# Reordering the compressed-block preparation of a two-layer hybrid decoder trunk

**Profiler page.** The page is one execution under the profiler, slowest core; times in us unless marked ns, Lnnn a source line. Parts: engine busy times, 40 slices in busy tenths (PEclk is TensorE's granted clock), DMA queues, the critical chain, the costliest instruction groups (busy, mean ns, idle before and its releaser), DMA issues.

```text
span 2168.2 us, 49711 instructions
## 1 busy us (share of the span) xinstructions
PE 2129.0 (98%) x14494; PEld 1827.8 (84%) x14494; DVE 1245.9 (57%) x2409; ACT 1191.3 (55%) x2285; POOL 1716.5 (79%) x1316
## 2 busy tenths in 40 slices
PE   7999999999999999999999999999999999999999
PEld 6777789999888888888877777899988888888887
DVE  6655548975666555423347564489666665554334
ACT  5455754555555554555555556655555555445565
POOL 6766768898888888888887676788888888888887
PEclk9999999999999999999999999999999999999999
DMA  7433434555544454565564343455554444545555
GB/s 269 153 132 119 164 125 166 179 181 170 167 163 166 162 168 165 170 209 193 189 244 145 127 135 128 150 175 182 174 174 164 164 164 165 169 168 194 188 192 174
DMA packets 100823, 367.88 MB, mean 170 GB/s; under 512 B 11520, under 2 KB 12032, under 8 KB 100480
## 3 DMA queue, kind: packets, MB, share of 16 engines
q1 hardware_dynamic: 97344, 354.46, 48.9%
q10 hardware_dynamic: 3392, 12.35, 1.5%
HBM read 365.72 MB, written 1.05 MB: 169 GB/s over the span
## 4 chain that ended last, share of the span: by engine, by line
PE 93%; issue 2%; ACT 2%; DVE 1%; POOL 1%; POOLq 0%; ACTq 0%; DVEq 0%
PE acc L1103 11%; PE acc L1192 11%; PE acc L1194 11%; PE acc L1193 11%; PE acc L861 6%; PE acc L863 6%; PE acc L862 6%; PE acc L1093 5%; PE acc L1095 5%; PE acc L1094 5%; PE acc L1102 5%; PE aux L1151 4%; PE aux L823 2%; POOL w_lo L463 1%; PE aux L968 1%
## 5 line engine op out<-in xcount | busy, mean ns | idle before, releaser
L463 POOL TENSOR_TENSOR w_lo<-raw,w_hi 128x512 fp32r<-128x512 f32 x1312 | 1716.3, 1320 | 442.1 <-ACT w_hi L494 328.7
L494 ACT ACTIVATE w_hi<-raw 128x512 fp32r<-128x512 f32 x1348 | 844.2, 629 | 684.5 <-PE acc L863 193.3
L1192 PE MATMUL acc<-w_hi,eg 128*128 128x512 f32 x1024 | 406.2, 397 | 0.0
L1194 PE MATMUL acc<-w_hi,eg 128*128 128x512 f32 x1024 | 399.6, 390 | 0.0
L1193 PE MATMUL acc<-w_lo,eg 128*128 128x512 f32 x1024 | 398.7, 389 | 0.0
L1103 PE MATMUL acc<-h_rows,w_hi 128*128 128x512 f32 x1024 | 362.5, 398 | 0.0
L1760 DVE TENSOR_TENSOR eg<-big,eg 128x256 fp32r<-128x256 f32 x256 | 169.3, 661 | 239.1 <-ACT eg L715 232.8
L1093 PE MATMUL acc<-h_rows,w_hi 128*128 128x256 f32 x1024 | 290.9, 284 | 2.1 <-POOL w_lo L463 1.1
L1094 PE MATMUL acc<-h_rows,w_hi 128*128 128x256 f32 x1024 | 289.8, 283 | 0.0
L1095 PE MATMUL acc<-h_rows,w_lo 128*128 128x256 f32 x1024 | 289.7, 283 | 0.0
L1102 PE MATMUL acc<-h_rows,w_lo 128*128 128x256 f32 x896 | 249.5, 278 | 0.0
(11 more groups left out here) (239 smaller groups left out, 2860.1 us busy)
## 6 DMA issues: line engine op xcount, KB each, us to landing
raw<-stream_dram SPq DMA_DIRECT2D x674, 512.0 KB, 3.3
big<-parb_dram ACTq DMA_DIRECT2D x2, 2128.0 KB, 9.6
big<-mem_dram ACTq DMA_DIRECT2D x3, 1024.0 KB, 5.3
big<-pm_dram ACTq DMA_DIRECT2D x2, 768.0 KB, 15.0
X<-x_dram ACTq DMA_DIRECT2D x1, 1024.0 KB, 7.1
out_dram<-X SPq DMA_DIRECT2D x2, 512.0 KB, 2.9
big<-parr_dram ACTq DMA_DIRECT2D x2, 448.0 KB, 11.4
big<-lnrow_dram ACTq DMA_DIRECT2D x2, 256.0 KB, 12.0
```

What stands on the lines that cost most here:

```text
L463: nc.gpsimd.tensor_tensor(w_lo[:, k % SLOTS, :], raw[:, k // PER_CHUNK, k % PER_CHUNK, :], w_hi[:, k % SLOTS, :].bitcast(F32), ALU.subtrac ...
L494: nc.scalar.activation(w_hi[:, k % SLOTS, :], raw[:, (k // PER_CHUNK) % RAW, k % PER_CHUNK, :], ACT.Copy).then_inc(hi_ready, 1)
L1192: pe_.matmul(dst, eg[:, q % 2, 0, ts], w_hi[:, slot, :], start=start, stop=False)
L1194: ins = pe_.matmul(dst, eg[:, q % 2, 1, ts], w_hi[:, slot, :], start=False, stop=stop)
```

**Starting point.**

- median of 3 runs: 2168.68 us (2168.07 to 2169.99)
- the profiled execution's own time: 2169.99 us
- its span: 2168.2 us
- TensorE (PE) busy: 2129.0 us, 98%
- GpSimd (POOL) busy: 1716.5 us, 79%
- VectorE (DVE) busy: 1245.9 us, 57%
- ScalarE (ACT) busy: 1191.3 us, 55%
- chain that ended last: PE 93%; issue 2%; ACT 2%; DVE 1%; POOL 1%

**Computes.**

```python
def nsa_attention(q, kv, gate_logits, q_norm, k_norm, cmp_pe, cmp_w1, cmp_w2):
    # kv: (B,S,6,G,dk) = [k_cmp, v_cmp, k_slc, v_slc, k_win, v_win]; S=256, G=2, dk=64
    q = rms_norm(q, q_norm)
    n_cmp = (S - L_CMP) // D_CMP + 1                 # 15 blocks of 32 tokens, 16 apart
    cmp_idx = np.arange(n_cmp)[:, None] * D_CMP + np.arange(L_CMP)[None, :]
    kv_raw = jnp.moveaxis(kv[:, :, 0:2], 2, 0)
    blocks = kv_raw[:, :, cmp_idx] + cmp_pe[:, None, None, :, None, :]
    hid = jax.nn.gelu(jnp.einsum('cbnlgd,clde->cbnge', blocks, cmp_w1))
    comp = jnp.einsum('cbnge,ced->cbngd', hid, cmp_w2)
    k_c = rms_norm(comp[0], k_norm[0]); v_c = comp[1]
    k_s = rms_norm(kv[:, :, 2], k_norm[1]); k_w = rms_norm(kv[:, :, 4], k_norm[2])
    ...                                              # compressed, selected and window attention
```

**Modification.** On VectorE, the read of the projection `z_kv1` is moved ahead of the duplication `rawd` and of all squares, so that these follow it. The eight adds that built the blocks from the transposed bank, 64 partitions each, are replaced by four copies out of the banks into a new region `KV2` (the upper 64 partitions shifted by one token) and eight adds on all 128 partitions, and all of it now stands behind the normalizations of keys and queries and the statistics of the gating branch. On TensorE the transposes `raw_T` move from the middle of the 16 pieces to behind the gate product `zg_p`, three pieces stand between the transposes of keys and of queries, and three later groups of pieces are one piece shorter each. On ScalarE the piece roundings are grouped differently around the square roots.

```diff
+        KV2 = region("KV2", 4 * S, 4, S)
 # ScalarE
                 root(ssh[:, 0:8], "mk_mean", "mk_sqrt")
-                hi(24)
+                hi(29)
+
                 root(ssh, "qk_mean", "qk_sqrt")
-                hi(5)
                 a.wait_pieces(LAST["z_sgu"])
...
                 root(mvr[:, :, 1], "ln_mean", "ln_sqrt")
-                hi(1)
+                hi(4)
                 a.wait_filled("hid_p")
...
-                hi(4)
+                hi(3)
                 a.wait("kc_mean")
                 a.step(nc.scalar.activation(ssk[0:32], ssk[0:32], ACT.Sqrt), "kc_sqrt")
-                hi(1)
-                hi(8, True)
+                hi(7, True)
 # TensorE
                     transposes(f"mk_T{i}", [mk[:, t, h * XD:(h + 1) * XD] for h in (2 * i, 2 * i + 1) for t in range(T)])
-                take(8)
-                e.wait("rawd_ready")
-                for i in range(2):
-                    transposes(f"raw_T{i}", [rawd[:, t, cg, :, :] for cg in (2 * i, 2 * i + 1) for t in range(T)])
-                take(8)
+                take(16)
...
                 fill(ins, "zg_p")
+                e.wait("rawd_ready")
+                for i in range(2):
+                    transposes(f"raw_T{i}", [rawd[:, t, cg, :, :] for cg in (2 * i, 2 * i + 1) for t in range(T)])
                 e.wait("knd_ready")
                 for br in range(2):
                     transposes(f"kn_T{br}", [knd[:, t, br, g, :, :] for g in range(KVG) for t in range(T)])
+                take(3)
                 e.wait("qn_ready")
...
                 fill(ins, "zg")
-                take(4)
+                take(3)
...
                 fill(pe_.matmul(bank("cmp_v")[:, 0:DK], hid_rep, w2[:, 1, :], start=True, stop=True), "cmp_v")
-                take(4)
+                take(3)
...
                 transposes("kc_T", [kcd[0:32]], waited=True)
-                take(3)
+                take(2)
 # VectorE
+                read_block("z_kv1", [(t, 0, 256, zkf[:, t, COL:768]) for t in range(T)]
+                           + [(t, 256, COL, zp[:, t, :]) for t in range(T)])
                 for t in range(T):
                     src = zkv[:, t, 0:2, :].rearrange("p c (g d) -> p (c g) d", g=2).unsqueeze(2).broadcast_to((P, 4, 2, DK))
                     d.step(V.tensor_copy(rawd[:, t], src), "rawd_ready" if t else None)
...
                 for br in range(2):
-                    if br:
-                        read_block("z_kv1", [(t, 0, 256, zkf[:, t, COL:768]) for t in range(T)]
-                                   + [(t, 256, COL, zp[:, t, :]) for t in range(T)])
                     kk = zkv[:, :, 2 + 2 * br, :].rearrange("p t (g c) -> p t g c", g=2)
...
                 mean(ssh, DK, "qk_mean")
-                for c in range(2):
-                    use = f"raw_T{c}"
-                    d.wait_filled(use)
-                    rows = bank(use).rearrange("p (g n l r) -> p g l n r", g=KVG, l=8, r=2)
-                    for lh in range(2):
-                        for r in range(2):
-                            ps = slice(r * DK, (r + 1) * DK)
-                            lp = slice(8 * lh, 8 * lh + 8)
-                            ins = V.tensor_tensor(blk[ps, c, lp, :, 0:N_CMP].rearrange("p l g n -> p g l n"),
-                                                  rows[ps, :, :, lh:lh + N_CMP, r],
-                                                  pe[ps, c, lp].unsqueeze(1).unsqueeze(3).broadcast_to((DK, KVG, 8, N_CMP)), ALU.add)
...
                 d.wait("qk_sqrt")
                 d.step(V.reciprocal(ssh, ssh))
...
                 d.step(V.tensor_scalar(mvr[:, :, 1], mvr[:, :, 1], 1.0, EPS, ALU.mult, ALU.add), "ln_mean")
+                for i in range(2):
+                    use = f"raw_T{i}"
+                    d.wait_filled(use)
+                    v = bank(use).rearrange("p (c s) -> p c s", c=2)
+                    d.step(V.tensor_copy(KV2[0:DK, 2 * i:2 * i + 2, :], v[0:DK]))
+                    d.step(V.tensor_copy(KV2[DK:P, 2 * i:2 * i + 2, 0:S - 1], v[DK:P, :, 1:S]), drains=use)
+                k2 = KV2.rearrange("p c (n l r) -> p l c n r", l=8, r=2)
+                for c in range(2):
+                    for lh in range(2):
+                        for g in range(KVG):
+                            src = k2[:, :, 2 * c + g, lh:lh + N_CMP, 0]
+                            add = pe[:, c, 8 * lh:8 * lh + 8].unsqueeze(2).broadcast_to((P, 8, N_CMP))
+                            d.step(V.tensor_tensor(blk[:, c, 8 * lh:8 * lh + 8, g, 0:N_CMP], src, add, ALU.add),
+                                   "blk_ready" if c and lh and g else None)
                 for br in range(2):
                     use = f"kn_T{br}"
```

**Effect.** Change in run time: +0.68%.

| | before | after |
|---|---|---|
| median of 4 runs, us | 2168.6 (2168.07 to 2169.99) | 2183.73 (2183.04 to 2184.79) |
| ratio, 95% interval | | 1.0068 [1.0053, 1.0085] |
| span of the profiled execution, us | 2168.2 | 2182.4 |
| TensorE (PE) busy, us | 2129.0 | 2133.3 |
| VectorE (DVE) busy, us | 1245.9 | 1246.9 |

The changed kernel is 0.7% slower, 15.1 us, some 7.5 us in each of two layers. The busy times hardly moved: what was added is waiting, and TensorE time at a lower clock.

What follows compares the result with a forecast made beforehand. TensorE, busy 98% of the span, was taken to bound the kernel. Later key transposes (+0.4 us) and new wait at the block product (about 0.7) gave +1.1 us a layer, +2.2 in all: 2170.9 us, range 2167.3 to 2175.5.

Steps and rivals of the forecast that it cites:

- TensorE bounds the kernel, and at most 3.8 us of stop can be won.: TensorE, busy 98% of the span, stops 1.89 us per layer ahead of the key transposes; two layers bound the gain.
- The stop ahead of the key transposes ends near 92.8 us.: ScalarE's table load, Gelu and gate copy end near 92.8, so key transposes start there against 92.45: +0.4 us.
- VectorE's copies and adds take an estimated 5.5 us.: VectorE's copies and adds, ahead of emptying the key banks, were estimated at 5.5 us against 3.48 before.
- The key banks come free near 103.5, TensorE arrives near 102.9, so it waits 0.7 us.: Ahead of the block product, which needs a key bank: about 0.7 us of new wait on TensorE per layer.
- A wait costs its own length.: TensorE's waits were added one to one: +1.1 us a layer, +2.2 us in all, within 0.2%.
- The way to a slower kernel.: Normalization keeps 4.76 us (key transposes at 95), adds cost twice: some 4 us a layer, 2176.7 us; slower had chance 0.22.

**Why the prediction was wrong.**

The prediction was 2170.9 us, a range of 2167.3 to 2175.5, and most weight on no change; the kernel took 2183.73 us, 15.1 us more than before.

**The main cause.** VectorE's new block work, four copies out of PSUM and eight adds from SBUF, takes 9.8 us a layer (94.77 to 104.61) where the old eight adds took 3.5. Most of it is the adds, 6.95 us, because they run beside GpSimd's subtractions. The PSUM banks of the transposed keys, which VectorE empties behind this work, are therefore freed late. TensorE stops 5.44 us ahead of the block product (64 small matmuls that need one of these banks), and it resumes at 1.2 GHz: the block product takes 3.64 us instead of 1.95. With the old adds put back at the new place, no copies, and all else of the change kept, the kernel took 2170.71 us, ratio 1.0006 [0.9997, 1.0016] to the kernel before.

Step by step:

- *TensorE bounds the kernel, and at most 3.8 us of stop can be won.* This held. The stop ahead of the key transposes went from 1.89 to 1.34 us a layer, 1.1 us won in two layers.
- *The stop ahead of the key transposes ends near 92.8 us.* It ended at 91.96. The mean of squares, now taken later, came at 88.0 us instead of the forecast 89.5, mainly since the duplication took 1.89 us instead of 2.97. The key normalization took 2.88 us instead of 4.76, shorter as forecast. It ended the stop, and not the copy that empties the bank of the gate product. A small miss, to the good side.
- *VectorE's copies and adds take an estimated 5.5 us.* This is the step that failed: they took 9.8. The copies took 2.85 us (0.68 to 0.69 each), so that 2.65 of the 5.5 was left for the adds, and they took 6.95. The prediction gives no working for the 5.5 and priced no GpSimd work beside the adds, though it expected the key normalization, which also reads two inputs from SBUF, to be shorter while GpSimd rests. An old add reads one input from PSUM and one from SBUF and takes 0.40 us, GpSimd busy or not. A new one reads both from SBUF: 0.37 us while GpSimd rests, 1.24 to 1.43 us while GpSimd runs its subtractions back to back. With GpSimd given three pieces fewer in that stretch and VectorE's program unchanged, the median add fell from 798 to 364 ns and the eight from 6.95 to 4.00 us; with the eight merged into four of twice the size they took 4.48 us and the kernel 2176.4 us. So beside GpSimd an add costs about one GpSimd instruction, and twice the size adds little: 1.24 to 1.43 us at 120 columns, 1.6 us at 240. The new adds differ from the old ones in partitions and strides too, but these are not needed for it: in the kernel before, an addition of two 128x512 inputs from SBUF took 0.69 us when GpSimd was at rest at its start and 1.24 us when GpSimd was already at work, and operations of that shape with one input from PSUM took 0.69 us either way. The Trainium skill, "SBUF — State Buffer", section "Who interferes with whom", says that a VectorE instruction with two SBUF inputs contends with a GpSimd instruction that reads SBUF, and one with at most one SBUF input outside the two-port modes does not. These traces agree: 1.24 to 1.43 us against 0.40 beside the same GpSimd work.
- *The key banks come free near 103.5, TensorE arrives near 102.9, so it waits 0.7 us.* The arrival was close (102.45); from the forecast start at 92.8, the old 6.1 us and three pieces of 4.2 us more add up to 103.1. The banks came free at 107.8, and the wait was 5.44 us.
- *A wait costs its own length.* The sum priced waits one to one and left out the clock. After the 5.44 us stop the granted clock was 0.50 of full speed (1.2 GHz), and the two small products behind it took 1.9 us longer in the first layer. The price does not go by the length of the stop alone: with GpSimd at rest the product took 1.96 us behind a stop of 2.44 us, while with the key banks emptied ahead of the copies and adds a stop of 2.23 us was followed by the lower clock (four transposes in 1.10 us instead of 0.66).
- *The way to a slower kernel.* It was priced at 2176.7 us, with the key normalization still at 4.76 us and the adds at twice their cost. The direction of the adds was the right one, but they came to 2.6 times what the 5.5 us left for them. The normalization was no part of the loss.

The sum in the first layer: 5.44 us of new wait, 1.93 us of lower clock (1.69 and 0.24 on the two products), 0.55 us won ahead of the key transposes, so 6.8 us; the first attention scores started 7.2 us later than before, and in the second layer 14.1 us later, which is the span's whole difference of 14.2.

How it divides between copies and adds: with the old adds and four idle copies of the same shapes the kernel took 2173.67 us, so the copies by themselves are worth 2 to 3 us, and the remaining 10 or so of the 13.0 us between 2170.71 (old adds, no copies) and 2183.73 needs the slow adds. Using all 128 partitions halved the columns of an add and won nothing here, since beside GpSimd the new adds were not bound by their columns. The Trainium skill, "VectorE: DVE Perf Modes", section "Rules for kernel authors", names copying PSUM to SBUF first as an option where many elementwise operations follow. In this case it lost: eight operations out of PSUM took 3.48 us, four copies and eight operations out of SBUF 9.8 us.

That the order of the change is harmless was shown only together with the old adds. With the emptying of the key banks moved ahead of copies and adds, GpSimd was idle beside the adds and they took 3.13 us, and yet the kernel took 2179.1 us: the wait then stood ahead of the query transposes, whose banks the copies emptied late, and the clock fell there.

**What to carry to other kernels.**

Before an operand moves from PSUM to SBUF, look at which engine works beside it: here a VectorE instruction with two SBUF inputs beside a steady stream on GpSimd cost about one GpSimd instruction (1.24 to 1.43 us for 0.37 us of its own work), so its price goes by the number of instructions more than by columns. Take a duration for a sum from a row with the same operand places and the same neighbour at work, or give it both prices in the range. And where a wait of TensorE grows, look at the granted clock behind it, as the wait may cost more than its length.

**What the runs showed of the hardware.**

- Four VectorE adds with both inputs in SBUF ran in step with four GpSimd subtractions of 1.3 to 1.5 us, one to one; alone, the same add took 0.36 us. Adds of twice the size took 0.58 us alone and 1.6 us in step.
- TensorE's granted clock fell to 1.2 GHz inside the 5.44 us stop and was back at 2.4 GHz some 7 us later, with the block product in between at 3.64 us instead of 1.95. A stop of 2.97 us (four adds) was followed by the lower level too (3.56 us), and so was one of 2.23 us (key banks emptied ahead of copies and adds: four transposes in 1.10 us instead of 0.66). Stops of 1.44 us (idle copies) and 2.44 us (GpSimd at rest) were not: the product took 1.95 and 1.96 us. So the length of a stop alone did not decide, and what did is not shown.
- The clock also fell in places that the change does not touch: in 278 to 282 us of the profiled execution before (0.58), and in three stretches of the one with GpSimd at rest.
- Work taken out of the way of one engine was missed by another: with three of GpSimd's pieces moved behind the adds, TensorE waited for pieces 3.2 us longer than in the changed kernel (5.7 against 2.5 us).
